# Squares of a norm summed in column strips of the array, in a two-layer recurrent decoder

### What is the reference?

```python
def _rmsnorm(x, w):
    xf = x.astype(jnp.float32)
    y = xf * lax.rsqrt(jnp.mean(xf * xf, axis=-1, keepdims=True) + EPS)
    return (y * w.astype(jnp.float32)).astype(x.dtype)
...
h = h + _rmsnorm(m, norm_mix_post[l])
f = _swiglu(_rmsnorm(h, norm_ffn_pre[l]), w_gate_up[l], w_down[l])
h = h + _rmsnorm(f, norm_ffn_post[l])
```

### Which lines change?

The squares of the first token half get a buffer of their own for each k (sq0). TensorE sums them four at a time: each of the four matmuls uses 32 columns of the ones and writes 32 partitions of bank 4. The partial sums of the four strips are copied by ScalarE into part2, scaled by 1/32, and one sum with the full matrix of ones adds them up. The copy stands between the second half's first and second rounding on ScalarE; the added sum stands ahead of the fifth step of the second half on TensorE, and the root mean of the first half moves from k = 3 to k = 5 of the second half.

```diff
--- before.py
+++ after.py
@@ -194,6 +194,8 @@
         MT = at("MT", A0, o, [P, NC, H, P])
 
         sq2 = at("sq2", A0, o, [P, KT, HC])
+        sq0 = at("sq0", A0, o + KT * HC, [P, KT, HC])
+        part2 = at("part2", A0, o + 2 * KT * HC, [P, HC])
         PT = at("PT", A0, o + NC * U, [P, NC, H, P])
         Ab = at("Ab", A0, o + 2 * NC * U, [P, H, NC, P])
         o += QKV * SEQ
@@ -452,6 +454,17 @@
 
         def nth_norm(l, n):
             return (l * 2 + n // 2) * HN
+
+        def nth_square(l, n, k, a):
+
+            at = nth_norm(l, n) + l
+            if l == 0 and n == 0:
+                return at + 2 * (k + 1)
+            return at + a * KT + k + 1 + (a if n else 0)
+
+        def part_at(l, n, a):
+
+            return nth_square(l, n, KT - 1, a) + 1
 
         def wait_free(eng, G):
 
@@ -691,8 +704,22 @@
                 pe.wait_ge(s["lo_split"], l * SLABS + n + 1)
 
             def add_sums(l, n, k, a):
-                pe.wait_ge(s["xsq_ready"], nth_norm(l, n) + nth(l, n, k, a))
+                pe.wait_ge(s["xsq_ready"], nth_square(l, n, k, a))
                 mm(PS[:, 4 + a, 0:HC], ones, sqh[:, k % 2, a, :], start=k == 0, stop=k == KT - 1).then_inc(s["x_sums"], 1)
+
+            def strip_sums(l, n, a, k0, last):
+
+                pe.wait_ge(s["xsq_ready"], nth_square(l, n, k0 + 3, a))
+                for j in range(4):
+                    rows = rows_at(j, QB)
+                    ins = mm(PS[rows, 4 + a, 0:HC], ones[:, 0:QB], (sq0)[:, k0 + j, :], start=k0 == 0, stop=last, skip_group_check=True)
+                if last:
+                    ins.then_inc(s["x_sums"], KT - 1 if k0 else KT // 2)
+
+            def strips_added(l, n, a):
+
+                pe.wait_ge(s["xsq_ready"], part_at(l, n, a))
+                return mm(PS[:, 4 + a, 0:HC], ones, part2[:], start=True, stop=n == 2 or a == 0)
 
             def sum_added(l, n, a):
                 pe.wait_ge(s["sq_added"], nth_added(l, n, KT - 2, a))
@@ -707,7 +734,7 @@
             def second_sums(l):
 
                 pe.wait_ge(s["second_added"], l + 1)
-                pe.wait_ge(s["xsq_ready"], nth_norm(l, 2) + HN)
+                pe.wait_ge(s["xsq_ready"], nth_square(l, 2, KT - 1, 1))
                 for k in (0, 1, KT - 2, KT - 1):
                     ins = mm(PS[:, 5, 0:HC], ones, sq2[:, k], start=k == 0, stop=k == KT - 1)
                 ins.then_inc(s["x_sums"], KT)
@@ -763,10 +790,14 @@
                     for a in range(2):
                         for k in range(KT):
                             pe.wait_ge(s["x_ready"], nth_norm(l, n) + nth(l, n, k, a))
-                            if k and not (n and a):
+                            if k and not n:
                                 add_sums(l, n, k - 1, a)
-                            if k == KT - 1 and not (n and a):
+                            if k == KT - 1 and not n:
                                 add_sums(l, n, k, a)
+                            if n and a == 0 and k == 5:
+                                strip_sums(l, n, 0, 0, False)
+                            if n and a and k == 4:
+                                strips_added(l, n, 0).then_inc(s["x_sums"], 1)
                             for u in range(2):
                                 if k == 0 and a == 0:
                                     wait_slab(l, n0 + u)
@@ -790,6 +821,8 @@
                                 third(k - 5, 1)
                         for k in range(KT - LAG, KT if n and a == 0 else KT - LAG):
                             third(k, 0)
+                        if n and a == 0:
+                            strip_sums(l, n, 0, 4, True)
                     if n:
                         second_sums(l)
                         for k in range(2, KT):
@@ -1315,7 +1348,10 @@
                 def square(n, k, src, a=None, l=l):
 
                     h = 0 if a is None else a
-                    if n % 2 == 0:
+                    if n == 2:
+                        A(sq0[:, k], src, ACT.Square).then_inc(s["xsq_ready"], 1)
+                        return
+                    if n == 0:
                         if k >= 2:
                             act.wait_ge(s["x_sums"], nth_norm(l, n) + nth(l, n, k - 2, 1 if a is None else a))
                         else:
@@ -1369,13 +1405,20 @@
                     else:
                         square_x(n, k, 1, l)
 
+                def strips_copied(n, a, l):
+
+                    act.wait_ge(s["x_sums"], nth_norm(l, n) + KT - 1)
+                    A(part2[:], PS[:, 4 + a, 0:HC], ACT.Copy, scale=1.0 / QB).then_inc(s["xsq_ready"], 1)
+
                 def second_x(n, l=l):
 
                     for k in range(KT):
                         round_x(n, k, 1, l)
+                        if n and k == 0:
+                            strips_copied(n, 0, l)
                         if k:
                             second_square(n, k - 1, l)
-                        if k == 3:
+                        if k == (5 if n else 3):
                             root_mean(n, 0, l)
                     second_square(n, KT - 1, l)
                     if n:
@@ -1921,9 +1964,9 @@
                             rest_x((n + 1) % 4, k, 1, layer)
                     rest_x((n + 1) % 4, KT - 1, 1, layer)
                     if n == 1:
-                        dve.wait_ge(s["xsq_ready"], nth_norm(l, 2) + KT + 4)
+                        dve.wait_ge(s["xsq_ready"], nth_square(l, 2, 3, 1))
                         step(V.tensor_tensor(sq2[:, 0:2], sq2[:, 0:2], sq2[:, 2:4], ALU.add))
-                        dve.wait_ge(s["xsq_ready"], nth_norm(l, 2) + KT + 6)
+                        dve.wait_ge(s["xsq_ready"], nth_square(l, 2, 5, 1))
                         V.tensor_tensor(sq2[:, 0:2], sq2[:, 0:2], sq2[:, 4:6], ALU.add).then_inc(s["second_added"], 1)
```

### What did one profiled run look like?

How to read it: one execution, slowest core, us unless ns; L and a number is a source line. 1 busy time by engine, 2 the same in 40 slices (tenths; PEclk the granted TensorE clock), 3 DMA queues, 4 the chain that set the end, 5 groups by cost and what they waited for, 6 DMA issues and landing times.

```text
span 1382.4 us, 29088 instructions
## 1 busy us (share of the span) xinstructions
PE 1362.3 (99%) x12172; PEld 1339.7 (97%) x12172; DVE 1039.6 (75%) x1675; ACT 634.8 (46%) x1230; POOL 100.5 (7%) x141
## 2 busy tenths in 40 slices
PE   8999999999999999999999999999999999999997
PEld 8999999999999999999989999999999999999996
DVE  7746796768999898754586458968789989886545
ACT  5235554557545455422442364545575445454221
POOL 0001221000000000011000012110000000000110
PEclk9999999999999999999999999999999999999999
DMA  6332243122333333355413313321232333333552
GB/s 210 107 107 78 67 116 105 45 69 81 103 108 114 101 101 108 115 174 183 130 62 108 111 60 99 107 94 36 79 92 93 120 95 112 104 106 121 176 178 93
DMA packets 67491, 147.46 MB, mean 107 GB/s; under 512 B 20128, under 2 KB 23584, under 8 KB 67360
## 3 DMA queue, kind: packets, MB, share of 16 engines
q1 hardware_dynamic: 59536, 119.90, 27.3%
q0 software_dynamic: 7824, 25.70, 5.5%
HBM read 132.79 MB, written 12.78 MB: 105 GB/s over the span
## 4 chain that ended last, share of the span: by engine, by line
PE 88%; DVE 8%; ACT 1%; issue 1%; DMA 1%; SPq 0%; DVEq 0%; ACTq 0%
PE PS L676 48%; PE PS L1231 8%; PE PS L1232 8%; PE PS L1233 8%; PE PS L682 5%; DVE Wl L1875 1%; DVE hT L1913 1%; DVE Xl L1892 1%; DVE mT L1912 1%; PE PS L870 1%; DVE conv L2002 1%; PE PS L1197 1%; PE PS L1016 1%; PE PS L842 1%; PE PS L854 1%
## 5 line engine op out<-in xcount | busy, mean ns | idle before, releaser
L1310 ACT ACTIVATE Wh<-stage 128x1024 fp32r<-128x1024 f32 x143 | 151.1, 1058 | 327.6 <-PE PS L676 299.5
L676 PE MATMUL PS<-Xh,Wh 128*128 128x260 f32 x1376 | 285.5, 289 | 2.9 <-DVE Xl L1934 2.2
L676 PE MATMUL PS<-Xh,Wl 128*128 128x260 f32 x1376 | 277.0, 283 | 0.0
L676 PE MATMUL PS<-Xl,Wh 128*128 128x260 f32 x1376 | 276.5, 282 | 0.0
L1875 DVE TENSOR_TENSOR Wl<-stage,Wh 128x1024 fp32r<-128x1024 f32 x143 | 174.6, 1222 | 105.7 <-ACT Wh L1310 105.0
L676 PEld LDWEIGHTS PS<-Xh,Wh 128*128 128x128 f32 x1376 | 211.4, 189 | 6.5 <-DVE Xl L1934 2.6
L676 PEld LDWEIGHTS PS<-Xh,Wl 128*128 128x128 f32 x1376 | 211.8, 188 | 0.0
L676 PEld LDWEIGHTS PS<-Xl,Wh 128*128 128x128 f32 x1376 | 211.7, 188 | 0.0
L1231 PE MATMUL PS<-XU,hiA 128*128 128x260 f32 x448 | 126.8, 283 | 0.0
L1231 PE MATMUL PS<-XU,hiB 128*128 128x260 f32 x448 | 126.8, 283 | 0.0
L1232 PE MATMUL PS<-XU,hiB 128*128 128x260 f32 x448 | 126.6, 283 | 0.0
(11 more groups left out here) (384 smaller groups left out, 2865.8 us busy)
## 6 DMA issues: line engine op xcount, KB each, us to landing
stage<-w_slabs SPq DMA_DIRECT2D x143, 512.0 KB, 3.3
raw<-w_slabs SPq DMA_DIRECT2D x136, 256.0 KB, 3.0
dst<-state_ret POOLq DMA_DIRECT2D x32, 256.0 KB, 3.8
dst<-state_gdn POOLq DMA_DIRECT2D x32, 256.0 KB, 3.8
out_gdn_sample<-dst POOLq DMA_DIRECT2D x16, 256.0 KB, 3.0
out_ret_sample<-dst POOLq DMA_DIRECT2D x16, 256.0 KB, 3.5
hT<-x_t SPq DMA_DIRECT2D x3, 520.0 KB, 6.5
out_y_t<-hT SPq DMA_DIRECT2D x3, 520.0 KB, 3.0
```

The lines of the kernel that those rows point to most:

```text
L676: ins = mm(pj(slot)[:, a], w[:, ws, pos, :], x[:, a, :], start=first and w is Wh and x is xh, stop=last and w is Wl)
L1310: A(Wh[:, G % NW], stage[:, G % NS], ACT.Copy).then_inc(s["hi_split"], 1)
```

### How fast was the old version?

| | |
|---|---|
| median of three runs | 1385.88 us (1385.72 to 1387.19) |
| profiled execution, its own time | 1384.18 us |
| its span | 1382.4 us |
| PE busy | 1362.3 us (99%) |
| DVE busy | 1039.6 us (75%) |
| ACT busy | 634.8 us (46%) |
| the chain that ended last, by engine | PE 88%, DVE 8%, ACT 1%, issue 1%, DMA 1% |
| sums of squares through sqb, L695 | 64 records, median 382 ns |

### Did it help?

Run time stayed within half a per cent, up by 0.23%.

| | before | after |
|---|---|---|
| median of 17 runs each | 1385.78 us (1384.31 to 1387.86) | 1389.23 us (1386.84 to 1389.81) |
| ratio, 95% interval | | 1.0023 (1.0016 to 1.0029) |
| profiled execution, its own time | 1384.18 us | 1389.33 us |
| its span | 1382.4 us | 1387.5 us |

The change makes the kernel slower, by 0.23%: 1385.78 x 0.0023 = 3.2 us (the two medians differ by 3.45 us).

What follows compares the result with a forecast made beforehand. VectorE was taken to pace the stretch from the second token half on, so TensorE's relief counts little. The copy's delay, 2 x 1.1 = 2.2 us, plus perhaps 0.2 for the root mean: 1385.9 + 2.4 = 1388.3 us, range 1385.0 to 1390.3.

Steps and rivals of the forecast that it cites:

- the wait of ScalarE's copy: ScalarE, second half's start: copy waits for first half's sums, second Xh follows it, VectorE is fed about 1.1 us later per layer.
- TensorE's relief: First gate and up tiles: eight full sums (3.5 us) replaced by strips and added sum (1.6); about 1.9 us per layer, little on path.
- The step that was mis-sized: TensorE, from first half's sixth rest (322.75): strip group 0.56, 39 matmuls 4.6, second group 0.56; sums end near 328.4 us.
- the later root mean: Root mean of the first half, moved later in the second half: perhaps 0.2 us more in the total.
- The way to the other side: First half: TensorE's lead brings out-sums, splits, rests earlier; about 1 us per layer kept, 1383.9 us; over 0.2% faster: chance 0.15.

### Why was the prediction right?

It said slower by 2.4 us, 1388.3 us, in a range of 1385.0 to 1390.3, and gave the wait of ScalarE's copy as the reason. The time was 1389.23 us, ratio 1.0023 (1.0016 to 1.0029), and the reason holds. The time alone would be weak support: the range also holds no change at all, and the highest chance, 0.48, went to a change within 0.2%, against 0.37 for slower by more, where the ratio fell.

**The main cause.** The copy of the strip sums stands behind ScalarE's first rounding of the second token half and waits for the last strip group, which is the last work of the first half on TensorE. ScalarE stands still for 2.88 us in either layer; the roundings behind the copy come late, VectorE stands idle 1.45 us for the second of them, and the stretch from the mixer norm's root mean to the second half's sums grows from 29.81 to 31.32 us in either layer, 3.0 us in all. With the copy put behind the fourth rounding, and all else of the change kept, that stretch was 29.83 us and the kernel 1385.52 us, level with the kernel before (ratio 1.0001). With the second strip group put ahead of the half's last 12 matmuls, the copy waited 1.45 us, that stretch was 29.90 us and the kernel 1385.49 us (ratio 1.0007). With the copy and its wait put into the kernel before, without strips and with the first half's last full sum moved to the end of that half, it was 31.93 us and the kernel 1390.06 us (ratio 1.0036). The Trainium skill, "PSUM — Partial Sum Buffer", section "Engine vs sequencer instructions", says that "ScalarE/VectorE/GpSimdE queues are strict FIFO". The trace agrees: the second rounding came 0.29 us after the copy's start (331.17 and 330.88), though its input had been written by 328.4 us.

**TensorE's relief was off the path.** The prediction put it at 1.9 us per layer and said that little of it counts, because VectorE, which makes the rests Xl that TensorE multiplies, paces the stage. So it was: the first half's last rests begin 0.01 us from where they did, taken against the stage's start, and TensorE waits for rests where it used to sum. The kernel with the copy behind the fourth rounding has the whole relief and no time from it.

**The step that was mis-sized.** The prediction counted 5.7 us from the sixth rest of the first half (322.75 us) to the end of that half's sums: a strip group, 39 matmuls, a second group. So it let the sums end near 328.4 us, the copy follow, and VectorE start the second half's second and third rest, which it makes as a pair, 1.1 us late. The copy began at 328.97 us, with both traces set to the same start of the stage, and the pair ended about 1.5 us late. A strip group was estimated at 0.56 us by its columns, and its eight records did take 0.58 us; but the interruption of TensorE's stream was 0.77 us, for about 0.1 is a gap ahead of the group (0.21 us from the last matmul's start, where 0.12 is usual) and as much a gap behind it. The first group began at 322.82 us and the half ended 6.02 us later, at 328.84 us, with no wait for a rest in between. That is 0.4 later than reckoned, half of it these gaps, the rest the later start and rounding (39 x 0.12 is 4.68, not 4.6); 1.1 + 0.4 makes the 1.5 us measured. The relief was eight full sums less two groups and the added sum, 3.52 - 2 x 0.77 - 0.44 = 1.5 us rather than 1.9. The 329.1 us that the prediction gave for the end of the half before was 329.36 by the next matmul's start; its sum does not use that figure. The Trainium skill, "TensorEngine Tiling (Array Packing)", section "Tiling Modes", says that a change of the tiling mode drains TensorE. The gap ahead of a group is what that would look like, since a full sum in the kernel before has none (316.88 to 317.00 us, 0.12), and no run here takes it apart. The gap behind is no sign of it: the same 0.22 us stands behind a matmul that had waited for a rest, with no strip near (322.79 to 323.01 us).

**The term that was not there.** The prediction added 0.2 us for the later root mean. VectorE's seventh rest of the second half does wait 0.32 us in the changed kernel, for a rounding that stands behind the root mean, but TensorE still has matmuls to do then: the kernel with the copy behind the fourth rounding has nearly the same wait (0.30 us) and a stretch within 0.02 us of before. In all the sum was 0.8 us short for the end of the half in two layers and had 0.2 too much here: 2.4 was forecast and 3.0 came.

**The way to the other side** was that TensorE's lead moves rests and splits of the first half forward, for 1383.9 us. They did not move (the last rests begin 15.14 us from the stage's start before and 15.15 after): in the kernel before, VectorE has no gap over 0.2 us between 309 us and the end of those rests at 323.7, so nothing that TensorE does earlier there can pull them forward.

### What carries over to other kernels?

A small operation that carries a result from one engine to another takes a place in an in-order engine, and the wait ahead of it is paid by whatever stands behind it: place it where its input is already there, and read from the trace how late the operations behind it may come. Here some 1.36 us of waiting were free and every further one was paid in full: 1.45 us cost 0.09, 2.88 us cost 1.51, and 3.48 us, with the copy alone put into the kernel before, cost 2.12. Before sums are made cheaper on an engine that shows 99% busy, see who paces that stretch: here VectorE did, and 1.5 us per layer taken off TensorE came back as waits.

### What did the runs show of the hardware that was not expected?

Four fp32 sums in column strips of 32, each with 260 columns moving, cost 0.77 us of TensorE's stream, against 0.44 us for one sum on the full array: 2.3 times less than four in a row (1.76 us), not four times.

The profiled run after the change lost 1.9 us before the stage, ahead of any changed instruction. Busy time by stretch, after the change, from 7 to 20 us of the span (busy time of each engine and its instructions, then the granted clock, the DMA share and GB/s):

```profile
7.00:11.00 4.00, 1.92 (x13) 1.50 (x13) 2.42 (x4) 2.54 (x5) 0.00 (x0) 1.00 1.02 380
11.00:15.00 4.00, 4.00 (x22) 4.00 (x23) 4.00 (x6) 4.00 (x7) 0.00 (x0) 0.57 1.05 401
15.00:20.00 5.00, 5.00 (x44) 5.00 (x43) 4.79 (x8) 4.26 (x8) 0.00 (x0) 1.00 0.63 216
```

From 11 to 15 us the granted clock was 0.57, for most of it the lower level of 1.2 GHz, after TensorE had stood idle 1.83 us for one of the first rests; in the profiled run before it stayed at 1.00, after an idle time of 1.34 us at that place. In the changed kernel with the copy or a strip group moved it fell there too; in the kernel before with only the copy added it did not, after 1.75 us. Single spans of this kernel are therefore no measure of a change of 3 us; stretches between like events inside the trace are.
